# Hybrid RG-LRU and mLSTM block: a convolution moved to GpSimd, two projections moved one period ahead

**Profile.** The page is one execution under the profiler, slowest core; times in us unless marked ns, Lnnn a source line. Parts: engine busy times, 40 slices in busy tenths (PEclk is TensorE's granted clock), DMA queues, the critical chain, the costliest instruction groups (busy, mean ns, idle before and its releaser), DMA issues.

```text
span 1679.1 us, 27693 instructions; the slowest of 8 cores (1648.3 to 1679.1 us)
## 1 busy us (share of the span) xinstructions
PE 1535.6 (91%) x8800; PEld 809.7 (48%) x8800; DVE 1008.9 (60%) x2260; ACT 1042.2 (62%) x1725; POOL 490.5 (29%) x1162
## 2 busy tenths in 40 slices
PE   4788899898999999999999989999899999999795
PEld 2444455444555445555455445554455554545342
DVE  3456566566576656675566656666567665666532
ACT  4667657574677756676566746767566765666411
POOL 6333324333222251124222232222512233220303
PEclk9789799999999999999999989999999999999898
DMA  8975457787544384444644455443734446333653
GB/s 163 217 166 146 92 136 174 187 190 230 181 136 138 93 259 122 132 143 134 219 131 127 121 181 175 133 143 90 257 119 140 126 138 214 111 116 113 209 180 126
DMA packets 128695, 260.53 MB, mean 155 GB/s; under 512 B 14376, under 2 KB 14760, under 8 KB 128552
## 3 DMA queue, kind: packets, MB, share of 16 engines
q1 hardware_dynamic: 115928, 235.69, 44.9%
q0 software_dynamic: 12624, 23.07, 9.4%
HBM read 244.02 MB, written 37.75 MB: 168 GB/s over the span
## 4 chain that ended last, share of the span: by engine, by line
PE 52%; DVE 18%; DMA 11%; issue 7%; ACT 6%; POOL 4%; SPq 1%; DVEq 0%; POOLq 0%; ACTq 0%
PE ps L575 51%; DMA wbf<-s_ring 5%; DVE s_ti L77 4%; DMA s_xt<-x 2%; DVE s_a2s L66 2%; DMA out<-s_xt 2%; POOL s_xt L66 2%; DVE s_scm L74 2%; DMA s_wx<-wgate 2%; DVE s_Cst L74 1%; DVE s_obuf L74 1%; DVE s_ymT L66 1%; ACT L63 1%; POOL s_rs L66 1%; DVE s_to_ L74 1%
## 5 line engine op out<-in xcount | busy, mean ns | idle before, releaser
L575 PE MATMUL ps<-s_xnT,s_ring 128*128 128x512 bf16 x3072 | 710.3, 382 | 10.2 <-DVE s_obuf L74 5.2
L575 PEld LDWEIGHTS ps<-s_xnT,s_ring 128*128 128x128 bf16 x3072 | 300.2, 99 | 359.0 <-issue 30.0
L63 ACT ACT_TABLE_LOAD x107 | 137.3, 1283 | 50.5 <-PE ps L575 48.0
L74 DVE SCALAR_TENSOR_TENSOR s_ti<-ps,s_ti 128x512 f32<-128x512 f32 x64 | 44.1, 689 | 170.4 <-ACT s_tz L63 170.4
L66 POOL TENSOR_TENSOR s_rs<-s_epsv,s_neghalf 128x4 f32<-128x4 f32 x32 | 32.6, 1020 | 381.5 <-DVE s_epsv L74 381.4
L63 ACT ACTIVATE s_hn<-s_to_,s_nmr,s_rs 128x256 bf16<-128x256 f32 x128 | 66.3, 588 | 120.9 <-DVE s_nmr L74 120.9
L63 ACT ACTIVATE s_trm<-ps 128x512 f32<-128x512 f32 x128 | 77.0, 601 | 100.7 <-PE ps L575 100.6
L575 PE MATMUL ps<-s_ring,s_yT 128*128 128x512 bf16 x512 | 122.9, 395 | 11.9 <-DMA s_ring<-wbf 10.0
L575 PE MATMUL ps<-s_ring,s_xnT 128*128 128x256 bf16 x1024 | 126.5, 278 | 0.0
L575 PE MATMUL ps<-s_ymT,s_ring 128*128 128x512 bf16 x512 | 120.9, 379 | 4.9 <-DVE s_scm L74 2.1
L71 POOL TENSOR_SCALAR s_scm<-s_c,s_pv 128x512 f32<-128x512 f32 x64 | 44.3, 692 | 273.9 <-DVE s_ymT L66 273.9
(11 more groups left out here) (156 smaller groups left out, 2648.0 us busy)
## 6 DMA issues: line engine op xcount, KB each, us to landing
s_ring<-wbf SPq DMA_DIRECT2D x624, 256.0 KB, 3.0
s_xt<-x SPq DMA_DIRECT2D x63, 512.0 KB, 4.8
s_ring<-wbig POOLq DMA_DIRECT2D x80, 256.0 KB, 7.3
wbf<-s_ring SPq DMA_DIRECT2D x80, 256.0 KB, 5.2
out<-s_xt SPq DMA_DIRECT2D x32, 512.0 KB, 5.9
s_yT<-wqkv POOLq DMA_DIRECT2D x2, 512.0 KB, 12.8
s_obuf<-x SPq DMA_DIRECT2D x1, 512.0 KB, 10.4
s_wv<-wqkv POOLq DMA_DIRECT2D x1, 512.0 KB, 22.5
```

Of the source, the lines that this page charges most:

```text
L63: return self.on(self.eng.activation(out, in_, func, **kw))
L74: return self.on(self.eng.scalar_tensor_tensor(out, a, s, b, op0, op1))
L575: return q.on(eng.matmul(out, lhsT, rhs, start=start, stop=stop))
```

**Starting point.**

| | before |
|---|---|
| time, median of 3 runs (lowest to highest) | 1680.27 us (1679.67 to 1680.54) |
| profiled execution: time / span | 1680.74 us / 1679.1 us |
| spans of the 8 cores | 1648.3 to 1679.1 us |
| TensorE matmul busy | 1535.6 us (91%) |
| ScalarE busy | 1042.2 us (62%) |
| VectorE busy | 1008.9 us (60%) |
| GpSimd busy | 490.5 us (29%) |
| mean granted TensorE clock, this core | 0.964 |

**Task.**

```python
xn = rms_norm(x, g_pre)
r_x, r_z, m_x, m_z, m_o, m_i, m_f, gate_r, gate_m = split(xn @ w_in)   # 1024 columns each, 4 for m_i, m_f
u = causal_dwconv(r_x, rg_conv_w, rg_conv_b)                # 4 taps, per channel
h_r = rg_lru(u, headwise(u, rg_w_a) + rg_b_a, headwise(u, rg_w_x) + rg_b_x, rg_lambda)
y_r = h_r * silu(r_z)
c = silu(causal_dwconv(m_x, ml_conv_w, ml_conv_b))
q, k, v = headwise(c, ml_w_q), headwise(c, ml_w_k), headwise(m_x, ml_w_v)
h_m = sigmoid(m_o) * mlstm_chunkwise(q, k, v, i_pre, logf)  # chunks of 128 tokens
y_m = (norm(h_m) * ml_norm_g + ml_skip * c) * silu(m_z)
y = sigmoid(gate_r) * (y_r @ w_branch_r) + sigmoid(gate_m) * (y_m @ w_branch_m)
out = x + rms_norm(y @ w_out, g_post)
```

**Change tried.** The RG-LRU convolution goes from TensorE to GpSimd, in float32: one pass of multiply and add, then three times a multiply into `tr` and an add. VectorE evicts rx as float32, ScalarE makes the bfloat16 copy in a step of its own (RU), and the matrices dgR are gone. MX and RX of a head go into gaps 5 to 8 of the period before it; the merges go mostly to gaps 0 to 4; RS goes to the end of its own period, RG behind the gaps 2 and 3.

```diff
+    if h == 3 and t < NT - 1:
+        gaps[0] += [("GA", t + 1, 0, 0)]
     if t > 0:
...
-        counts = ((1, 0, 1, 1, 1, 2, 1, 1, 1, 1), (1, 1, 1, 1, 1, 1, 1, 1, 1, 1),
-                  (1, 1, 1, 1, 1, 1, 1, 1, 1, 0), (0, 1, 1, 1, 0, 0, 0, 0, 0, 0))
+        counts = ((2, 1, 2, 2, 2, 0, 0, 0, 0, 1), (2, 2, 1, 2, 2, 0, 0, 0, 0, 1),
+                  (2, 1, 1, 2, 2, 0, 0, 0, 0, 1), (0, 1, 1, 1, 0, 0, 0, 0, 0, 0))
...
+    if h < 3 or t < NT - 1:
+        n, i = (t, h + 1) if h < 3 else (t + 1, 0)
+        gaps[5] += [("MX", n, i, 0)]
+        gaps[6] += [("MX", n, i, 1)]
+        gaps[7] += [("RX", n, i, 0)]
+        gaps[8] += [("RX", n, i, 1)]
     if h == 3 and t > 0:
         p = t - 1
         for s in range(NSUB):
-            gaps[5 + s] += [("WO", p, s, 0), ("WO", p, s, 1), ("WM", p, s, 0)]
-            gaps[6 + s] += [("WY", p, s, 0)]
+            gaps[4 + s] += [("WO", p, s, 0), ("WO", p, s, 1), ("WM", p, s, 0)]
+            gaps[5 + s] += [("WY", p, s, 0)]
...
 def period(t, h, prev, gaps):
     if prev:
-        yield ("RS", *prev, 0)
         yield ("E0", *prev, 0)
...
-    yield ("MX", t, h, 0)
+    yield ("CV", t, h, 0)
+    if prev:
+        yield ("RB", *prev, 0)
+    yield ("CV", t, h, 1)
     if prev:
         yield ("E1", *prev, 0)
-    yield ("MX", t, h, 1)
-    if prev:
         yield ("EH", *prev, 0)
...
         yield ("RB", *prev, 1)
-    yield ("CV", t, h, 0)
-    yield ("CV", t, h, 1)
+    yield ("RC", t, h, 0)
...
     yield ("MZ", t, h, 0)
-    yield ("RC", t, h, 0)
     yield ("MZ", t, h, 1)
+    if prev:
+        yield ("ET", *prev, 0)
+    yield ("SC", t, h, 0)
     yield ("RC", t, h, 1)
-    yield ("SC", t, h, 0)
...
+    yield from gaps[2]
+    yield ("RU", t, h, 0)
     yield ("RG", t, h, 0)
-    yield from gaps[2]
-    yield ("RG", t, h, 1)
...
     yield ("MO", t, h, 0)
+    yield ("RU", t, h, 1)
+    yield ("RG", t, h, 1)
...
+    yield ("RS", t, h, 0)
     yield ("L2", t, h, 3)
...
 # TensorE
-            elif st == "RC":
...
-                for jj in range(4):
-                    inst = mm(b, dgR[:, s, jj, :], rxb[:, s, jj:jj + T], jj == 0, jj == 3)
-                inst.then_inc(pe_ru, 1)
 # ScalarE
-            elif st == "RC":
-                q.wait_ge(pe_ru, n + 1)
+            elif st == "RU":
+                q.wait_ge(p_u, 7 * n + 7)
                 q.wait_ge(pe_rg, 2 * (n - 1))
-                q.act(ubf[:, s, :], bank(BANK["ru", n]), AF.Identity, bias=pv[:, PV_RCB, c:c + 1]).then_inc(a_u, 1)
-                q.wait_ge(v_b, n - 1)
-                q.act(u32[:, s, :], bank(BANK["ru", n]), AF.Identity, bias=pv[:, PV_RCB, c:c + 1]).then_inc(a_u, 1)
+                q.act(ubf[:, s, :], u32[:, s, :], AF.Copy).then_inc(a_u, 1)
 # VectorE
-                q.cp(rxb[:, s, 3:3 + T], bank(BANK["rx", n])).then_inc(v_rxb, 1)
+                q.cp(rx32[:, s, 3:3 + T], bank(BANK["rx", n])).then_inc(v_rx, 1)
 # GpSimd
+            elif st == "RC":
+                n = 2 * g + s
+                c = 2 * i + s
+                q.wait_ge(v_rx, n + 1)
+                q.wait_ge(p_hiR, n + 1)
+                q.wait_ge(v_b, n - 1)
+                q.wait_ge(a_a, 2 * (n - 2) + 2)
+                q.ts(u32[:, s, :], rx32[:, s, 3:3 + T], pv[:, PV_RCW + 3, c:c + 1], pv[:, PV_RCB, c:c + 1],
+                     ALU.mult, ALU.add).then_inc(p_u, 1)
+                for jj in range(3):
+                    q.wait_ge(p_u, 7 * n + 1 + 2 * jj)
+                    q.ts(tr[:, s, :], rx32[:, s, jj:jj + T], pv[:, PV_RCW + jj, c:c + 1], 0.0,
+                         ALU.mult, ALU.add).then_inc(p_u, 1)
+                    q.wait_ge(p_u, 7 * n + 2 + 2 * jj)
+                    q.tt(u32[:, s, :], u32[:, s, :], tr[:, s, :], ALU.add).then_inc(p_u, 1)
```

More of the change, by code:

```diff
@@ L118, in gap_steps @@
         gaps[0] += [("X1", n, 0, a)]
[L119 to L123, removed]
+        gaps[3] += [("X2", n, 0, a)]
+        gaps[4] += [("X3", n, 0, a), ("X1", n, 0, b)]
+        gaps[6] += [("X2", n, 0, b)]
+        gaps[8] += [("X3", n, 0, b)]
     if h == 3 and t < NT - 1:
         n = t + 1
-        gaps[0] += [("GA", n, 0, 0)]
         gaps[2] += [("GB", n, 0, 0)]
@@ L143, in period @@
     if prev:
-        yield ("RS", *prev, 0)
         yield ("E0", *prev, 0)
-    if not prev:
-        yield ("GA", t, 0, 0)
-    yield ("MX", t, h, 0)
+    yield ("CV", t, h, 0)
+    if prev:
+        yield ("RB", *prev, 0)
+    yield ("CV", t, h, 1)
     if prev:
         yield ("E1", *prev, 0)
-    yield ("MX", t, h, 1)
-    if prev:
         yield ("EH", *prev, 0)
[L154 to L163, removed]
         yield ("RB", *prev, 1)
-    yield ("CV", t, h, 0)
-    yield ("CV", t, h, 1)
+    yield ("RC", t, h, 0)
     if t == 0:
         yield ("QW", t, h, 0)
-    if prev:
-        yield ("ET", *prev, 0)
     if not prev:
@@ L227, in steps @@
     yield ("DR", -1, 3, 0)
+    yield ("GA", 0, 0, 0)
+    yield ("MX", 0, 0, 0)
+    yield ("MX", 0, 0, 1)
+    yield ("GB", 0, 0, 0)
+    yield ("RX", 0, 0, 0)
+    yield ("GB", 0, 1, 0)
+    yield ("RX", 0, 0, 1)
+    yield ("GB", 0, 2, 0)
     prev = None
@@ L233, in steps @@
     p = NT - 1
-    yield ("RS", *prev, 0)
     yield ("E0", *prev, 0)
     yield ("GM", p, 0, 0)
+    yield ("RB", *prev, 0)
     yield ("E1", *prev, 0)
     yield ("EH", *prev, 0)
-    yield ("RB", *prev, 0)
     yield ("RB", *prev, 1)
@@ L312, in build @@
     wif = sb("wif", [128, 8, 36], BF16)
-    dgR = sb("dgR", [128, 2, 4, 128], BF16)
     dgM = sb("dgM", [128, 2, 4, 128], BF16)
-    rxb = sb("rxb", [128, 2, 3 + T], BF16)
+    rx32 = sb("rx32", [128, 2, 3 + T])
     mxb = sb("mxb", [128, 2, 3 + T], BF16)
-    hisR = sb("hisR", [128, KC, 3], BF16)
+    hisR = sb("hisR", [128, KC, 3])
     hisM = sb("hisM", [128, KC, 3], BF16)
@@ L400, in build @@
     st_out = [sem("st_out0"), sem("st_out1")]
-    pe_xT, pe_if, pe_gt, pe_rx, pe_ru, pe_rg, pe_rz = [
-        sem(n) for n in ("pe_xT", "pe_if", "pe_gt", "pe_rx", "pe_ru", "pe_rg", "pe_rz")]
+    pe_xT, pe_if, pe_gt, pe_rx, pe_rg, pe_rz = [
+        sem(n) for n in ("pe_xT", "pe_if", "pe_gt", "pe_rx", "pe_rg", "pe_rz")]
     pe_mx, pe_mc, pe_mz, pe_q, pe_qw, pe_kb, pe_vv, pe_mo = [
@@ L412, in build @@
         sem(n) for n in ("a_c", "a_cb", "a_mz", "a_q", "a_v", "a_to", "a_C", "a_hn", "a_tf", "a_ss2")]
-    v_set, v_xnT, v_gst, v_g, v_gx, v_rh, v_wt, v_rxb, v_u, v_b, v_hs, v_hh, v_yr = [
-        sem(n) for n in ("v_set", "v_xnT", "v_gst", "v_g", "v_gx", "v_rh", "v_wt", "v_rxb", "v_u", "v_b",
+    v_set, v_xnT, v_gst, v_g, v_gx, v_rh, v_wt, v_rx, v_u, v_b, v_hs, v_hh, v_yr = [
+        sem(n) for n in ("v_set", "v_xnT", "v_gst", "v_g", "v_gx", "v_rh", "v_wt", "v_rx", "v_u", "v_b",
                          "v_hs", "v_hh", "v_yr")]
@@ L420, in build @@
     v_y1, v_y2, v_yT, v_ob = [sem(n) for n in ("v_y1", "v_y2", "v_yT", "v_ob")]
-    p_set, p_rstd, p_dgR, p_hoR, p_hiR, p_dgM, p_hoM, p_hiM, p_c0, p_h0, p_scm, p_rs, p_ms, p_m2, p_rs2, p_out, p_wif = [
-        sem(n) for n in ("p_set", "p_rstd", "p_dgR", "p_hoR", "p_hiR", "p_dgM", "p_hoM", "p_hiM", "p_c0", "p_h0",
+    p_set, p_rstd, p_u, p_hoR, p_hiR, p_dgM, p_hoM, p_hiM, p_c0, p_h0, p_scm, p_rs, p_ms, p_m2, p_rs2, p_out, p_wif = [
+        sem(n) for n in ("p_set", "p_rstd", "p_u", "p_hoR", "p_hiR", "p_dgM", "p_hoM", "p_hiM", "p_c0", "p_h0",
                          "p_scm", "p_rs", "p_ms", "p_m2", "p_rs2", "p_out", "p_wif")]
@@ L459, in build @@
         elif st == "RX":
-            groups.append((("rx", n), [(v_rxb, n + 1)]))
-        elif st == "RC":
-            groups.append((("ru", n), [(a_u, 2 * n + 2)]))
+            groups.append((("rx", n), [(v_rx, n + 1)]))
         elif st == "RG":
@@ L733, in tensor_program @@
                 q.wait_ge(ld_wx, 16)
-                q.wait_ge(a_u, 2 * n + 2)
+                q.wait_ge(a_u, n + 1)
                 c = 2 * i + s
@@ L976, in vector_program @@
                 q.wait_ge(pe_rx, n + 1)
+                q.wait_ge(p_u, 7 * (n - 2) + 7)
                 q.wait_ge(p_hoR, n - 1)
-                q.cp(rxb[:, s, 3:3 + T], bank(BANK["rx", n])).then_inc(v_rxb, 1)
+                q.cp(rx32[:, s, 3:3 + T], bank(BANK["rx", n])).then_inc(v_rx, 1)
             elif st == "QW":
@@ L1047, in vector_program @@
                     q.wait_ge(a_ti, 2 * m + 2)
-                    q.wait_ge(a_u, 2 * m + 2)
+                    q.wait_ge(a_u, m + 1)
                     q.stt(u32[:, p, :], ti[:, p, :], 1.0, u32[:, p, :], ALU.add, ALU.mult).then_inc(v_u, 1)
@@ L1149, in gpsimd_program @@
             elif st in ("DM", "DR"):
-                buf, hist, dg, row0 = (mxb, hisM, dgM, PV_MCW) if st == "DM" else (rxb, hisR, dgR, PV_RCW)
-                v_in, pec, p_ho, p_hi, p_dg = ((v_mxb, pe_mc, p_hoM, p_hiM, p_dgM) if st == "DM" else
-                                               (v_rxb, pe_ru, p_hoR, p_hiR, p_dgR))
+                buf, hist = (mxb, hisM) if st == "DM" else (rx32, hisR)
+                v_in, p_ho, p_hi = (v_mxb, p_hoM, p_hiM) if st == "DM" else (v_rx, p_hoR, p_hiR)
```

(12 more changed lines are left out.)

**After the run.** Change in run time: +8.5%.

The changed kernel takes 1825.22 us (median of 4 runs, 1823.2 to 1849.57) against 1680.4 us of the kernel before (4 runs beside it): ratio 1.0855, 95% interval 1.0834 to 1.0876, so 8.6% slower. In some executions the cores of one die show a lower granted clock and take longer; the ratios leave these out, and from here on the times given are medians without them (1824.9 us here).

A forecast was written before the change was run, and what follows sets the result against it. The prediction took TensorE to bound the kernel: 1680 us less 55 us of convolution matmuls, less 20 us at tile borders, plus 20 us of waiting in tile 0, gave 1625 us, range 1595 to 1665 us.

The forecast's parts named there:

- TensorE bounds the kernel, so whatever leaves its queue leaves the time (55 us): Later tiles: TensorE is busy 385.94 of 400 us; four convolution matmuls fewer save 0.86 us in each of 64 blocks.
- The sum: Whole kernel: 1680 us before, less 55 for matmuls, less 20 at tile borders, plus 20 of waiting, gives 1625 us.
- GpSimd: 6.3 us a block, the second block ready 19 us into the period, needed after 28 us: GpSimd's four passes and three additions a block; ready before TensorE's second gate product where merges fill the head.
- The 3.3 us for the matrices that go: GpSimd's dgR work that disappears, 3.3 us a period (8 x 0.432), set against 12.6 us added for two blocks.
- Tile 0, the first, where no merges fill the head: 5 us of waiting for GpSimd in each of 4 periods, 20 us: Tile 0: TensorE reaches the second gate product after about 14 us and waits for GpSimd's block, 20 us in all.
- The border of two tiles gives 20 us: Seven tile borders: the 3.43 us wait for the mx cast and half-clock matmuls go; 30 us held, 20 counted.
- The way to slower: GpSimd's additions double beside VectorE, TensorE waits in tile 0 and last heads, weight loads delay the convolution: about 1700 us; slower 0.11.

**Why the prediction was wrong.**

1625 us were forecast (1595 to 1665 us) and 1825 us measured. The main cause of the slowdown is the convolution's new path through GpSimd and ScalarE: in one and the same order of steps the kernel with it has a ratio of 1.0855 to the kernel before, and that with the convolution on TensorE 1.0216, although the path takes 55 us of matmuls off TensorE. Two parts of it were taken away. The place of the bfloat16 copy in ScalarE's queue: moved ahead of the evictions it stood behind, the time fell by 52 us. The length of GpSimd's passes and what they slow on VectorE: with one pass of seven left (three taps left out), it fell by 70 us. With both it fell by 125 us, to 1.0105. The other 2.2% are the order of the steps: with the first BR (a projection by the branch weights that needs all of yrT) and three merge steps around it one gap later, so that BR no longer stands right behind RZ and RY, which make the last part of yrT, and with the convolution on TensorE, the ratio was 1.002.

Point by point:

- *TensorE bounds the kernel, so whatever leaves its queue leaves the time (55 us).* This step failed first. TensorE was busy 385.94 of 400 us, but in an order where four projections (mx and rx, 1.9 us each) and the convolution of mx stood in the head of a period ahead of the transposes ET. They covered the chain of small steps that ends in ET: power on GpSimd, nmr on VectorE, hn on ScalarE. In the new order two projections stand there besides that convolution, and TensorE waits for the chain: the waits for hn were 5.4 us in all before, 51.5 us after, and 50.7 to 52.3 us in the kernels with the copy moved, with one pass, and with both. They were 18.0 us in the new order with the RG-LRU convolution still on TensorE, where one block of it (0.86 us) stands ahead of ET, and where nmr took 0.16 us, not 0.46 us; the shares of these two were not separated. So most of the 55 us came back as waits: even with the copy moved and six passes of seven left out the kernel took 1699.8 us, where the same order with all the matmuls took 1721.0 us.
- *The sum had no term for ScalarE.* The new step there, the copy of u to bfloat16 (RU), was not counted; its 0.62 us replace two evictions of 0.7 us. But it made TensorE's next gate products wait for an engine that itself waited for TensorE: 80.3 us of waits in all, mostly 1.3 us at a time, with GpSimd done over 5 us earlier in the steady period that was read. It is the largest entry of TensorE's waits; moving the copy gave 52 us.
- *GpSimd: 6.3 us a block, the second block ready 19 us into the period, needed after 28 us.* The timing was right in the steady period that was read (ready after 20.8 us, used after 27 us), the size of a block too low: 8.0 to 9.6 us. An addition was put at half of one of twice the columns, 1.17 us; its mean was 1.47 us (shortest 1.26 us, longest 2.06 us beside VectorE). A multiply was put at 0.69 us; the means were 0.87 and 0.97 us. What the passes did to VectorE was not in the sum at all: VectorE's busy time rose from 1008.9 to 1076.8 us, and was 1013.8 us with one pass. (The 3.3 us for the matrices that go are their busy time a period; 8 x 0.432 is 3.5.)
- *Tile 0, the first, where no merges fill the head: 5 us of waiting for GpSimd in each of 4 periods, 20 us.* The size was right: three waits of 8.4, 6.7 and 4.5 us for the copy of u, 19.5 us. That it fits so closely is in part luck, since GpSimd's blocks were longer than in the sum.
- *The border of two tiles gives 20 us.* The wait for the cast of mx went (19.2 us, 7 times), but a new one came in the same stretch: BR's first column, put right behind RZ, waited for yrT 7 times, 20.4 us. Behind one of these, after 2.41 us without a matmul, the granted clock between 887.2 and 890.2 us was 0.50, the lower of the two levels (1.2 against 2.4 GHz), and the eight matmuls of BR took 3.43 us against 1.89 us; at four more of the seven places they took 3.2 to 3.6 us. This place of one merge step was in the diff, and the prediction passed over it. The gain itself did not come either: with the step moved away and the convolution on TensorE the order gave a ratio of 1.002; waits for hn (20.0 us, 5.4 us before) and for the eviction szm on ScalarE (9.3 us, none before) stand there in place of those for the cast.
- *The way to slower* was named as GpSimd's additions at twice their length, with TensorE waiting for them: 1700 us. They came out 25% above the 1.17 us of the sum, and TensorE's long waits for the gate product were in tile 0 only. GpSimd's passes did cost 70 us, but much of it elsewhere: with one pass left TensorE's waits for the copy of u fell by 14 us, those for szm, which waits for VectorE's ymT, by 22 us, and those for a small step of the gates on ScalarE, which waits for GpSimd's step SC behind the passes, by 10 us. With the weight loads it went the other way round: the changed kernel has one wait of 6.5 us for a weight load from GpSimd's queue, which the kernel before and the one with one pass do not have.

In the kernel before, ymT, a product of two SBUF tiles on VectorE, took 692 ns in the mean, and 1097 ns in the changed kernel; ti, with one input from PSUM, took 689 and 688 ns. On VectorE and GpSimd the Trainium skill, "GPSIMD Engine Reference", section "Specifications", says that their SBUF interfaces are shared, with contention for VectorE instructions that have two SBUF inputs. This trace agrees. GpSimd's shortest addition of 128x512 took 1.26 us, VectorE's product of the same shape (a2s, before) 0.69 us. The Trainium skill, "GPSIMD Engine Reference", section "Engine selection", puts GpSimd at about twice VectorE's time for two-input operations. This agrees too, at 1.8 times.

Open: what of the 55 us could be had. The head's chain was tried once, by putting hn ahead of the eviction of the convolution of mx; the waits for hn fell to 22.8 us, new waits for that eviction, 45 us in all, came up, and the time was 1805.6 us in one run against 1773.3 us. No kernel joined the moved copy, the later BR and a convolution on GpSimd.

**What to carry to other kernels.**

A busy share of 96% says that an engine is the limit only as long as its own work hides the chains between the other engines; before work is taken off it, count what else stands between each product and its first use once the matmuls in between are gone. When a step moves to another engine, write down for each engine's queue what the new step stands behind: a copy behind an eviction of the matmuls just issued makes the fast engine wait a round trip, however early its data is ready. One order change can hide in a tuple of counts; moving four merge steps one gap further gave back 2%.

**What the runs showed of the hardware.**

GpSimd's passes and VectorE's operations with two SBUF inputs slowed each other: additions of 128x512 float32 on GpSimd took 1.26 to 2.06 us, ymT on VectorE 0.69 us before and up to 1.77 us after, while the large operations with a PSUM input kept their time (ti 689 and 688 ns).

Small operations are hit too: nmr (128x4) rose from 161 to 460 ns in the mean. It was 459 ns with one pass as well, so the additions are not the reason. What runs beside nmr in both kernels is the first pass, a multiply that starts right behind the power; nmr starts during it and ends with it:

```profile
922.27 1.21 POOL L71 TENSOR_SCALAR s_u<-s_rx,s_pv 128x512 f32<-128x512 f32 x1
...
923.02 0.47 DVE L74 SCALAR_TENSOR_TENSOR s_nmr<-s_mv,s_rs 128x4 f32<-128x4 f32 x1
```

Where the pass started only after nmr (hn ahead of the eviction of the convolution of mx), or did not exist (the convolution on TensorE), nmr took 163 and 162 ns.
